# An eight-core two-layer trunk kernel: three steps of the first mixer reordered, and late weight blocks issued one pick earlier

## The diff under test

In the first mixer, block 4's (KF) splits are no longer done as whole items ahead of step 0: VectorE takes step 0's maximum before all four rests, and ScalarE takes step 0's exponentials after the rounding of quarters 0 and 1 instead of after all four. In step 4 TensorE does the transposes and values of earlier pairs before the logits. The turning of the first half of the mixed rows, `mixT 0`, moves from ahead of step 9 to behind it, and the first output product follows step 10 in one piece of four chunks. In the second part, the load of the late blocks waits for one pick fewer.

```diff
-FIRST += [("begin", QF, 0)] + split(3, 2, 3) + [("exp table",), ("T", QD, 0), ("masks",)] + split(4, 0) + [("in", QF, 0)] + split(4, 1)
-FIRST += roundings(4, 2, 3) + [("step", 0)] + rests(4, 2, 3) + [("cum",), ("begin", KF, 0), ("step", 1), ("in", KF, 0), ("T", QF, 0)]
+FIRST += [("begin", QF, 0)] + split(3, 2, 3) + [("exp table",), ("T", QD, 0), ("masks",)] + roundings(4, 0) + [("in", QF, 0)] + roundings(4, 1)
+FIRST += [("step", 0)] + roundings(4, 2, 3) + rests(4, 0, 1, 2, 3) + [("cum",), ("begin", KF, 0), ("step", 1), ("in", KF, 0), ("T", QF, 0)]
...
-FIRST += [("begin", VF, 1), ("step", 6), ("in", VF, 1), ("step", 7), ("step", 8), ("mixT", 0), ("step", 9)]
-FIRST += [("outs", 0, 0, 2), ("step", 10), ("outs", 0, 2, 4), ("mixT", 1), ("outs", 1, 0, 2), ("outs", 0, 4, C), ("outs", 1, 2, C)]
+FIRST += [("begin", VF, 1), ("step", 6), ("in", VF, 1), ("step", 7), ("step", 8), ("step", 9)]
+FIRST += [("mixT", 0), ("step", 10), ("outs", 0, 0, 4), ("mixT", 1), ("outs", 1, 0, 2), ("outs", 0, 4, C), ("outs", 1, 2, C)]
...
-            sp.wait_ge(pick_used, used_events(LAST_PICK - 2))
+            sp.wait_ge(pick_used, used_events(LAST_PICK - 3))
             for n in LOAD_ORDER[LATE_BLOCK:]:
                 load_block(n)
...
-            def attention_step(k):
+            def step_logits(k):
...
+            def step_values(k):
                 u = k - LEAD
...
+            def attention_step(k):
+                if k == DIFF_HEADS:
+                    step_values(k)
+                    step_logits(k)
+                else:
+                    step_logits(k)
+                    step_values(k)
```

## The computation

```python
for l in range(DEPTH):                       # DEPTH = 2
    h = rmsnorm(x, norm_mix[l])
    if l == 0:
        # logits with cumulated forget gates; softmax(q1 k1) - lam * softmax(q2 k2), then rmsnorm per head
        x = x + mixer_fox_diff(h, ab_w_in, ab_f_bias, ab_lambda, ab_subln, ab_w_out, lam_init, cos, sin)
    else:
        x = x + mixer_swa(h, c_w_in, c_sinks, c_w_out, cos, sin)
    h = rmsnorm(x, norm_ffn[l])
    x = x + peer_ffn(h, peer_w_q[l], peer_sub_keys[l], peer_u[l], peer_v[l])
return rmsnorm(x, norm_final)

def peer_ffn(...):                           # per token
    q = h @ w_q                              # 8 heads x 2 halves x 128
    s = q . keys; top 16 of each half; top 16 of the 256 sums
    act = gelu(u[experts] . h)
    return sum(softmax(top_s) * act * v[experts])
```

## Where the time went without the edit

| what | value |
|---|---|
| median of 3 runs | 692.42 us (691.3 to 693.38) |
| profiled execution, its own time | 696.82 us |
| its span on the slowest core (core 5) | 694.6 us |
| spans of the 8 cores | 681.8 to 694.6 us |
| PE / DVE / ACT / POOL busy | 70% / 53% / 36% / 25% |
| chain that ended last | DMA 39%, PE 32%, DVE 13%, issue 8%, ACT 6% |
| largest item of the chain | DMA slots<-uv,route, 36% |
| HBM read | 217.40 MB, 313 GB/s over the span |

### Its profile

How to read it: one execution, slowest core, us unless ns; L and a number is a source line. 1 busy time by engine, 2 the same in 40 slices (tenths; PEclk the granted TensorE clock), 3 DMA queues, 4 the chain that set the end, 5 groups by cost and what they waited for, 6 DMA issues and landing times.

```text
span 694.6 us, 6147 instructions; the slowest of 8 cores (681.8 to 694.6 us)
## 1 busy us (share of the span) xinstructions
PE 484.1 (70%) x1871; PEld 243.3 (35%) x1871; DVE 369.3 (53%) x954; ACT 252.2 (36%) x704; POOL 176.5 (25%) x173
## 2 busy tenths in 40 slices
PE   8999989378676687686786595396665888433332
PEld 4786665243332332332332342132221644101000
DVE  3778423774653653753744743833433427838444
ACT  4797331223343243242242343332322441524222
POOL 1000000324233233243242243142320003252530
PEclk9999989689989989989999989889999995555555
DMA  8996898999999999999999999999999999999994
GB/s 220 334 326 224 259 323 248 269 335 336 329 306 326 335 326 316 331 326 324 326 334 330 334 331 333 337 311 328 339 341 316 294 327 335 331 332 339 343 334 164
DMA packets 29074, 217.93 MB, mean 314 GB/s; under 512 B 3313, under 2 KB 3825, under 8 KB 6001
## 3 DMA queue, kind: packets, MB, share of 16 engines
q0 software_dynamic: 23184, 167.78, 72.5%
q1 hardware_dynamic: 5762, 49.70, 22.9%
q10 hardware_dynamic: 96, 0.07, 0.0%
HBM read 217.40 MB, written 0.13 MB: 313 GB/s over the span
## 4 chain that ended last, share of the span: by engine, by line
DMA 39%; PE 32%; DVE 13%; issue 8%; ACT 6%; POOL 1%; SPq 0%; ACTq 0%; DVEq 0%; POOLq 0%
DMA slots<-uv,route 36%; PE ps_lg L1602 15%; DMA ring<-w 3%; PE ps_mm L1410 2%; PE ps_mm L1349 2%; ACT L806 1%; PE ps_mm L1355 1%; PE ps_mm L1352 1%; ACT diag L815 1%; PE ps_lg L1597 1%; POOL slots L636 1%; PE ps_mm L1533 1%; ACT gates L808 1%; DVE route L1153 1%; DVE route L1156 1%
## 5 line engine op out<-in xcount | busy, mean ns | idle before, releaser
L1602 PE MATMUL ps_lg<-slots,diag 128*128 128x512 f32 x508 | 260.4, 654 | 128.7 <-ACT diag L815 128.7
L1183 DVE SCALAR_TENSOR_TENSOR product<-slots,h_rows 128x1024 bf16<-128x1024 f32 x160 | 194.3, 1226 | 236.4 <-DMA slots<-uv,route 236.3
L636 POOL DMA_INDIRECT slots<-uv,route x159 | 169.5, 1066 | 444.1 <-PE ps_lg L1602 261.1
L1602 PEld LDWEIGHTS ps_lg<-slots,diag 128*128 128x128 f32 x508 | 97.5, 205 | 284.0 <-ACT diag L815 193.5
L806 ACT ACTIVATE gates<-dots 128x1 f32<-128x1 f32 x160 | 32.3, 202 | 252.6 <-DVE product L1183 252.2
L1597 PE MATMUL ps_lg<-slots,diag 128*32 128x256 f32 x256 | 31.9, 611 | 60.6 <-ACT diag L815 60.6
L815 ACT ACTIVATE diag<-cf,gates 128x128 f32<-128x128 f32 (+1 forms) x158 | 61.2, 388 | 5.2
L808 ACT ACTIVATE gates<-gates,route 128x1 f32<-128x1 f32 x159 | 47.3, 297 | 5.2
L1597 PEld LDWEIGHTS ps_lg<-slots,diag 128*32 128x32 f32 x256 | 6.9, 139 | 86.1 <-ACT diag L815 86.0
L987 DVE TENSOR_TENSOR w_lo<-ring,w_hi 128x1024 fp32r<-128x1024 f32 x24 | 28.7, 1222 | 8.4 <-ACT w_hi L670 8.1
L670 ACT ACTIVATE w_hi<-ring 128x1024 fp32r<-128x1024 f32 x24 | 24.6, 1053 | 4.6 <-DMA ring<-w 4.5
(11 more groups left out here) (234 smaller groups left out, 510.6 us busy)
## 6 DMA issues: line engine op xcount, KB each, us to landing
ring<-w SPq DMA_DIRECT2D x13, 2048.0 KB, 13.2
ring_behind<-w SPq DMA_DIRECT2D x5, 2048.0 KB, 20.0
ring<-w SPq DMA_DIRECT2D x8, 512.0 KB, 13.7
slots<-uv,route POOLq DMA_INDIRECT x161, 17.0
keys<-keys_t SPq DMA_DIRECT2D x2, 1024.0 KB, 15.1
slots<-w SPq DMA_DIRECT2D x1, 2048.0 KB, 14.8
h_t<-x_t SPq DMA_DIRECT2D x2, 512.0 KB, 7.9
xo<-x SPq DMA_DIRECT2D x1, 512.0 KB, 12.7
```

Of the source, the lines that this page charges most:

```text
L636: pool.indirect_dma_start(out=slots[:, s * 2 * D:(s + 1) * 2 * D], out_offset=None, in_=uv[l], in_offset=bass.IndirectOffsetOnAxis(ap=idx[ ...
L1183: dve.scalar_tensor_tensor(out=product[:, k % 2, :], in0=slot(i)[0], scalar=1.0, in1=h_rows[:], op0=ALU.mult, op1=ALU.mult, accum_out=dots ...
L1602: ins = pe.matmul(ps_lg[:, half, :], diag[:, i % DIAGS, :], slot(i)[1][:, half * COLS:(half + 1) * COLS], start=(k == 0), stop=(k == last))
```

## Measured

About level: a run takes 0.44% more time than it did.

The changed kernel takes 696.58 us in the median of 8 runs (694.56 to 700.16), the kernel before 693.19 us in 8 runs. The ratio is 1.0044, 95% interval 1.0023 to 1.0066. The prediction said 690.2 us, in a range of 687.2 to 693.2.

What follows compares the result with a forecast made beforehand. TensorE was taken to bound the kernel at the changed mixer, and full DMA engines the gathers after it. Gains of 0.8 + 0.4 + 0.4 = 1.6 us, plus 0.6 us, made 2.2 us: 690.2 us, range 687.2 to 693.2 us.

Steps and rivals of the forecast that it cites:

- step 1's wait: First mixer: step 1's logits wait 1.01 us for step 0's exponentials; coming about 2 us sooner, these would gain 0.8 us.
- step 4's: First mixer: step 4's logits wait 0.69 us; values ahead of them fill it, but logits come later, so 0.4 us gain.
- the turning of the mixed rows: First mixer: its 1.46 us wait for the differential heads' norm mostly stays, smaller by step 9's transposes; 0.4 us gain.
- the late blocks: Around the last gathers: blocks starting about 3 us sooner fill most of a DMA hole; 0.6 us net gain.
- Steps 0 and 4: First mixer: the two gains counted at step 1's logits, 0.8 us, and at step 4's logits, 0.4 us.
- a hole in DMA traffic: Around the last gathers: DMA share only 0.52 and 0.58 for 4 us, 1.8 us of full rate lost.
- strongest rival: Second mixer starts late: 2 MB blocks slow the last two gathers by 2 to 3 us; 693.5 us; slower had chance 0.09.

## Afterwards

### Why the prediction was wrong

The prediction was a gain of 2.2 us: 0.8 from step 1's wait, 0.4 from step 4's, 0.4 from the turning of the mixed rows, 0.6 from the late blocks. The kernel became 0.44% slower (ratio 1.0044, interval 1.0023 to 1.0066). The main cause is two losses of about the same size, of which the mixer's own gain pays for one. One is TensorE's clock behind the moved turning: with the turning moved beside the two edits of steps 0 and 4 the ratio went from 0.9966 to 1.0002. The other is DMA traffic moved ahead of the gather that layer 0 ends on: with the late blocks asked for sooner, alone, the ratio was 1.0031 (1.0008 to 1.0054). Multiplied, 1.0002 x 1.0031 = 1.0033, inside the interval of the whole.

- **Steps 0 and 4, predicted at 1.2 us in all (0.8 and 0.4): right in sign and about right in total, but the split was wrong, and that the total came out is in part luck.** TensorE's waits of 1.01 us for step 0's exponentials and 0.35 us for a rounded quarter both went. Step 4's wait of 0.69 us went too, but the wait for the rest of the weights behind it grew from 0.38 to 0.99 us; if that is the same wait pushed back, which no run with one of the two edits alone shows, step 4's edit was worth nearly nothing. In idle time 0.35 + 1.01 + 0.69 + 0.38 - 0.99 = 1.44 us were gained; with the two edits alone the first gather came 1.3 us sooner in the mean (122.59 to 121.32 us), and the ratio was 0.9966 (0.9945 to 0.9987).

- **The turning of the mixed rows, predicted at a gain of 0.4 us: this step failed.** The dependency was read rightly: step 9's values need an eviction that VectorE does just behind the norm. The consequence was not. The wait was 1.46 us and became 1.51 us, so nothing was gained. What the prediction set aside was the clock: it noted granted clocks of 0.77 and 0.80 around this place on one core, did not ask what other cores had, and allowed only for a clock that stays or gets better. In the kernel before, three of eight cores kept 1.00 from 92 to 106 us there and one had 0.88; in the new order all eight had 0.76, that is nearly 7 us at 1.2 instead of 2.4 GHz, or 3.4 us of work. Moved alone, beside the two edits above, the turning brought the first gather from 121.32 to 123.47 us. With 13 unused transposes in the same wait, and the order untouched, all eight kept 1.00, the first gather went from 123.47 to 119.98 us, and the ratio from 1.0002 to 0.9968. The Trainium skill, "TensorE: Matmul & The Clock Gate", "Part 1: The HAM clock gate", has the clock gate stand either at half or at full rate; the windows of 2 us inside the fall, at 0.50, and those after it, at 1.00, agree. Its section "HAM oscillation" has the array fall back to half rate when it waits between bursts of matmuls, there for DMA; in the two kernels whose wait was filled with unused transposes, one for each order, it did not fall on any of sixteen cores.

- **The late blocks, predicted at a gain of 0.6 us: this step failed too.** It was said that the blocks would fill a hole in DMA traffic worth 1.8 us, that the engines are full from then on, and that the last gathers would pay at most 1.2 us of it. The hole was filled, but the engines were not full afterwards: the blocks ended sooner, and a hole opened ahead of layer 1's first gather, which waits for its routing, not for DMA (share 0.37 and 0.52 over 10 us on one core with this edit alone, 0.98 and 1.00 before; over the 12 us ahead of that gather 0.82 in the mean of the cores, 0.99 before). The last gather came 4.86 us behind the one before it instead of 2.61 us: 2.25 us, where at most 1.2 us had been counted for the last gathers. On TensorE that is a longer wait, and the clock fell behind it on three of eight cores, on none before, which the prediction did not count; in the whole change it fell on five, and on one of them (core 4) the first product of the second mixer took 5.38 us, against 3.69 us on core 5 of the kernel before. From layer 1's first gather on, 1.8 us came back; that this is because fewer bytes of blocks were left to share with fits the full engines at that place before, but was not tested. The mean core lost 0.7 us in the timed runs and the slowest 1.6 us, and the metric is the slowest; why the cores spread more stays open. The prediction named this way as its strongest rival, at 693.5 us and with a chance of 0.09 for slower: the delay of the last gathers by 2 to 3 us stood there and was given too little weight, against a gain that was counted at a place where it couldn't last.

- **Size against dose.** Asked for three picks sooner, the blocks cost 2.29% (ratio 1.0229, 1.0190 to 1.0269), and each of the last two gathers of layer 0 was used 9.3 and 9.5 us behind the one before. Layer 0's last product began 17 us later in the mean of the cores than in the kernel before, about the time that the 6 MB of blocks take (18 us at 340 GB/s, an estimate from the rate in the windows), and the engines then stood idle, so the time was not won back. The Trainium skill, "DMA: Bandwidth & Descriptors", section "Queues, rings and completion order", has each DMA engine take turns between its queues, a packet at a time. The runs agree in that the blocks did not queue behind the older gathers but slowed them, and that the gathers still landed while blocks were moving; how the engines switched was not seen here.

### What to carry to other kernels

Before a transfer is moved up into a hole in DMA traffic, find what will be asked for at its new end: a gain there lasts only if the next request is ready, while the transfers it now runs beside are delayed at once, and the last of them may be the one that the next stage waits for. A wait on TensorE costs its length and, if the clock falls, more in what follows: here 3.4 us behind a wait of 1.5 us. Look at the granted clock of every core at that place, and in more than one profile: behind a wait of one length it fell on five to seven cores of eight in one order and on all eight in another. Moving a wait is not removing it; a few unused transposes inside it were worth 0.34% in the order that needed them, and no measurable time in the other.

### What was not expected of the hardware

Two waits of nearly equal length (1.46 and 1.51 us, each soon behind one of 0.67 us) had different effects: the clock fell on five of eight cores ahead of the turning and on eight of eight ahead of step 9's values; in three more profiles with the turning in its old place (steps 0 and 4 alone, and the late blocks alone one and three picks sooner) it fell on six, seven and seven, on most of them for half as long. Which cores escape differed from one profile to the next. What tells the two places apart stays open; only the fill was tried.

With the blocks asked for three picks sooner, the last two gathers of 1 MB beside 6 MB of blocks took over 9 us each, where such gathers otherwise land about 3 us apart. An even share between the two would have let these 2 MB end after some 4 MB of traffic, about 12 us at 340 GB/s (an estimate, from the rate in the windows); the later of the two was used 18.8 us after the gather before them (550.56 - 531.77). In that time the engines moved 6.4 MB at that rate, so at least two thirds of it were blocks. The gathers were not held until the blocks were through, though: another 1.3 MB moved after the last of them, when nothing but blocks was left.
